# The opening of a two-layer backbone: raw modulation weights as TensorE's stationary side, tokens in four pieces

### What is the reference?

```python
mod = jax.nn.silu(c) @ w_mod[l] + b_mod[l]            # latent tokens
sh1, sc1, gt1, sh2, sc2, gt2 = jnp.split(mod[:, None, :], 6, axis=-1)
mod_c = jax.nn.silu(c_ctx) @ w_mod[l] + b_mod[l]      # context tokens
...
h = modulate(rms_norm(x, g_norm1[l]), sh1, sc1)       # h * (1 + scale) + shift
hc = modulate(rms_norm(xc, g_norm1[l]), csh1, csc1)
gq, gk, gv, dq, dk, dv, cu = project_heads(h @ w_in[l], *qk_gains, rope)
```

### What was edited?

Five things change together.

- In each group's products the 128x128 blocks of the raw weights are the stationary side and the two silu columns stream. The result is columns, four per group (`first_cols`), in four PSUM places; VectorE reads them from there. The row copies of ScalarE and the turns of TensorE are gone.
- The tokens are loaded in four pieces, after four weight groups instead of two, and ScalarE squares each piece as it lands. The last two groups are loaded after the first two projection tiles.
- TensorE takes the sums of the first normalisation after four groups; before, they stood after four groups and one pair of turns.
- VectorE first multiplies the tokens by the root alone (`bare`), and ScalarE makes the high part with gain and shift in one step. VectorE computes the gained and shifted value (`shifted`) and subtracts the high part (`low`): three operations per chunk instead of two.
- `FIRST` lies 8192 columns further up in SBUF. The first two weight splits of ScalarE stand before its work on the tokens.

```diff
-        with nc.sbuf_tensor("FIRST", [P, 2 * MOD_FIRST, KC * P], F32) as FIRST:
-            pass
+        with nc.sbuf_tensor("BELOW", [P, 2 * KC * TOK - 4 * D], F32):
+            with nc.sbuf_tensor("FIRST", [P, 2 * MOD_FIRST, KC * P], F32) as FIRST:
+                pass
...
+        def first_cols(n):
+            o = 512 * (n // 2 % 2)
+            return sco[n % 2][:, o:o + 4]
...
             first_groups(0)
-            sp.dma_start(X[:, :, :], xT).then_inc(S("x"), 16)
-            for i in range(1, MOD_FIRST // 2):
-                first_groups(i)
+            first_groups(1)
+            for i in range(4):
+                sp.dma_start(X[:, 2 * i:2 * i + 2, :], xT[:, 2 * i:2 * i + 2, :]).then_inc(S(f"x{i}"), 16)
+            first_groups(2)
...
                     if l == 0 and t == 2:
+                        first_groups(3)
...
-            def first_rows(n):
+            def weigh_first(n):
                 pe.wait_ge(S(f"f_load{n}"), 16)
-                if n >= 2:
-                    pe.wait_ge(S("f_row"), n - 1)
-                for k in range(KC):
-                    mm = nc.tensor.matmul(sco[0][0:2, 512 * (n % 2):512 * (n % 2) + MOD_GROUP], SC[:, k, :],
-                                          FIRST[:, 2 * n + k // 4, k % 4 * MOD_GROUP:(k % 4 + 1) * MOD_GROUP],
-                                          start=k == 0, stop=k == KC - 1)
+                if n >= 4:
+                    pe.wait_ge(S("f_sum"), n - 3)
+                for b in range(2):
+                    for k in range(KC):
+                        o = k % 4 * MOD_GROUP + b * P
+                        mm = nc.tensor.matmul(first_cols(n)[:, 2 * b:2 * b + 2], FIRST[:, 2 * n + k // 4, o:o + P], SC[:, k, :],
+                                              start=k == 0, stop=k == KC - 1)
                 mm.then_inc(S("f_full"), 1)
...
             for n in range(MOD_FIRST):
-                first_rows(n)
-                if n == 1:
+                if n == 4:
                     pe.wait_ge(S("consts"), 16)
-                if n == 3:
                     norm(0, 0, TOK)
-                for m in {1: (0, 1), 3: (2, 3), 6: (4, 5), 7: (6, 7)}.get(n, ()):
-                    first_turn(m)
+                weigh_first(n)
...
                     norm_root(n)
+                    hi()
+                    hi()
                     for j in range(KC):
-                        if j in (1, 3):
-                            hi()
-                        for r in {2: (4,), 3: (5,), 4: (6,), 5: (7,)}.get(j, ()):
-                            first_row(r)
-                        gained_hi(l, k, j, n)
+                        act.wait_ge(S("f_gain"), j // 2 + 1)
+                        act.wait_ge(S("xn"), j + 1)
+                        for a, w, s in norm_parts(n):
+                            fn(H[:, 0, j, a:a + w], MM[:, j, a:a + w], ACT.Identity, scale=A[:, l, k, j, s:s + 1],
+                               bias=MOD[:, l, SH1, j, s:s + 1], sem="ngh")
...
             for j in range(KC):
+                act.wait_ge(S(f"x{j // 2}"), 16)
                 fn(MM[:, j, :], X[:, j, :], ACT.Square, sem="nsq")
...
+                    def bare(j):
+                        tt(MM[:, j, 0:n], X[:, j, 0:n], R[:, 0:n], ALU.mult).then_inc(S("xn"), 1)
...
+                    def shifted(j):
+                        dve.wait_ge(S("f_gain"), j // 2 + 1)
+                        dve.wait_ge(S("xn"), j + 1)
+                        for a, w, s in norm_parts(n):
+                            nc.vector.tensor_scalar(X[:, j, a:a + w], MM[:, j, a:a + w], A[:, l, k, j, s:s + 1],
+                                                    MOD[:, l, SH1, j, s:s + 1], ALU.mult, ALU.add).then_inc(S("xsh"), 1)
...
+                    def low(j):
...
+                        tt(H[:, 1, j, 0:n], X[:, j, 0:n], H[:, 0, j, 0:n].bitcast(F32), ALU.subtract).then_inc(S("h_ready"), 1)
...
+                    bare(0)
+                    bare(1)
+                    shifted(0)
+                    for j in range(2, 5):
+                        bare(j)
+                        shifted(j - 1)
+                        low(j - 2)
+                    bare(5)
+                    low(3)
+                    bare(6)
+                    bare(7)
+                    for j in (4, 6):
+                        columns(j // 2)
+                        shifted(j)
+                        shifted(j + 1)
+                        low(j)
+                        low(j + 1)
```

More of the change, by code:

```diff
@@ L241, in build @@
         MROW = [R[0:4, 64 + MOD_GROUP * i:64 + MOD_GROUP * (i + 1)] for i in range(2)]
-        FROW = [G[0:2, 16 + 256 * i:16 + 256 * (i + 1)] for i in range(2)]
         first = [g for i in range(MOD_FIRST // 2) for g in (i, i + MOD_FIRST // 2)]
@@ L855, in norm @@
                     close_aux(nc.tensor.matmul(dst[:, 0:w], ONES, MM[:, KC - 1, a:a + w], start=False, stop=True))
-            def first_rows(n):
+            def weigh_first(n):
                 pe.wait_ge(S(f"f_load{n}"), 16)
-                if n >= 2:
-                    pe.wait_ge(S("f_row"), n - 1)
-                for k in range(KC):
-                    mm = nc.tensor.matmul(sco[0][0:2, 512 * (n % 2):512 * (n % 2) + MOD_GROUP], SC[:, k, :],
-                                          FIRST[:, 2 * n + k // 4, k % 4 * MOD_GROUP:(k % 4 + 1) * MOD_GROUP],
-                                          start=k == 0, stop=k == KC - 1)
-                mm.then_inc(S("f_full"), 1)
[L868 to L875, removed]
+                if n >= 4:
[5 more added lines that the diff above has]
+                                              start=k == 0, stop=k == KC - 1)
+                mm.then_inc(S("f_full"), 1)
             pe.wait_ge(S("silu_c"), 1)
             for n in range(MOD_FIRST):
-                first_rows(n)
-                if n == 1:
+                if n == 4:
                     pe.wait_ge(S("consts"), 16)
-                if n == 3:
                     norm(0, 0, TOK)
-                for m in {1: (0, 1), 3: (2, 3), 6: (4, 5), 7: (6, 7)}.get(n, ()):
-                    first_turn(m)
+                weigh_first(n)
             pe.wait_ge(S("scx"), 1)
@@ L1352, in _ @@
             fn(LM[:, 8:12], LM[:, 0:4], ACT.Exp, sem="lam_exp")
[L1354 to L1362, removed]
             for j in range(KC):
+                act.wait_ge(S(f"x{j // 2}"), 16)
                 fn(MM[:, j, :], X[:, j, :], ACT.Square, sem="nsq")
-            first_row(2)
-            first_row(3)
             for l in range(DEPTH):
@@ L1754, in first_sum @@
                 g = first[n]
-                dve.wait_ge(S("f_turned"), n + 1)
-                tt(MOD1[:, g * 4:g * 4 + 4], sco[1][:, 512 * (n % 2):512 * (n % 2) + 4], V[:, V_BMOD + g * 4:V_BMOD + g * 4 + 4],
+                dve.wait_ge(S("f_full"), n + 1)
+                tt(MOD1[:, g * 4:g * 4 + 4], first_cols(n), V[:, V_BMOD + g * 4:V_BMOD + g * 4 + 4],
                    ALU.add).then_inc(S("f_sum"), 1)
@@ L1803, in norm, with columns @@
                 if (l, k) == (0, 0):
[L1804 to L1813, removed]
+                    def bare(j):
+                        tt(MM[:, j, 0:n], X[:, j, 0:n], R[:, 0:n], ALU.mult).then_inc(S("xn"), 1)
+                    def columns(i):
+                        first_sum(2 * i)
+                        first_sum(2 * i + 1)
+                        first_gain(i)
+                    def shifted(j):
[5 more added lines that the diff above has]
+                    def low(j):
+                        pieces = len(norm_parts(n))
+                        c.step("ngh", pieces)
+                        dve.wait_ge(S("xsh"), pieces * (j + 1))
+                        dve.wait_ge(S("ngh"), c.at("ngh"))
+                        tt(H[:, 1, j, 0:n], X[:, j, 0:n], H[:, 0, j, 0:n].bitcast(F32), ALU.subtract).then_inc(S("h_ready"), 1)
[16 more added lines that the diff above has]
+                        low(j + 1)
                     return
```

### What did one profiled run look like?

One profiled execution on the slowest core, in us unless ns is written; L12 is line 12 of the kernel. 1 busy time (PEld: TensorE's weight loads), 2 busy tenths in 40 slices (PEclk: granted clock), 3 DMA queues, 4 the chain that ended last, 5 costly groups with the idle time before them and its releaser, 6 DMA issues.

```text
span 2511.4 us, 34741 instructions
## 1 busy us (share of the span) xinstructions
PE 2411.4 (96%) x13568; PEld 2171.6 (86%) x13568; DVE 1223.0 (49%) x1901; ACT 1114.2 (44%) x2219; POOL 999.6 (40%) x771
## 2 busy tenths in 40 slices
PE   7999999999989989999999998998999999999999
PEld 4888999889989989999999997777777877788887
DVE  5666677799943331111111126767878973311111
ACT  4666666542253253323322336656664253422222
POOL 2211122176555435555554542111224655444443
PEclk9999999999999999999999999999999999999999
DMA  6100111032223323333333322011112224233333
GB/s 247 43 26 26 34 43 43 18 103 86 75 94 118 121 65 112 118 107 112 114 107 98 118 71 89 26 43 34 43 40 70 93 87 137 81 99 99 95 97 96
DMA packets 117393, 209.07 MB, mean 83 GB/s; under 512 B 13680, under 2 KB 30320, under 8 KB 117104
## 3 DMA queue, kind: packets, MB, share of 16 engines
q1 hardware_dynamic: 117232, 206.86, 25.8%
HBM read 202.62 MB, written 4.19 MB: 82 GB/s over the span
## 4 chain that ended last, share of the span: by engine, by line
PE 51%; DVE 9%; ACT 3%; issue 2%; POOL 0%; DVEq 0%; ACTq 0%
PE acc L577 15%; PE acc L579 14%; PE acc L578 14%; DVE X L1674 4%; PE sco L699 2%; DVE RB L1551 1%; DVE M L1551 1%; ACT M L1006 1%; PE sco L749 1%; PE aux L762 1%; PE aux L577 1%; PE aux L578 1%; PE aux L579 1%; DVE NM L1594 1%; ACT RB L1006 1%
## 5 line engine op out<-in xcount | busy, mean ns | idle before, releaser
L499 POOL TENSOR_TENSOR WLO<-STG,WHI 128x512 fp32r<-128x512 f32 (+2 forms) x760 | 995.6, 1337 | 1493.4 <-ACT WHI L1002 1493.0
L577 PE MATMUL acc<-H,WHI 128*128 128x384 f32 (+2 forms) x1976 | 714.3, 361 | 19.7 <-DVE H L1780 12.1
L578 PE MATMUL acc<-H,WHI 128*128 128x384 f32 (+2 forms) x1976 | 696.4, 352 | 0.0
L579 PE MATMUL acc<-H,WLO 128*128 128x384 f32 (+2 forms) x1976 | 696.4, 352 | 0.0
L1002 ACT ACTIVATE WHI<-STG 128x512 fp32r<-128x512 f32 (+2 forms) x760 | 409.8, 591 | 488.9 <-PE acc L579 433.2
L577 PEld LDWEIGHTS acc<-H,WHI 128*128 128x128 f32 x1976 | 375.4, 190 | 49.2 <-issue 19.6
L579 PEld LDWEIGHTS acc<-H,WLO 128*128 128x128 f32 x1976 | 374.4, 189 | 25.7
L578 PEld LDWEIGHTS acc<-H,WHI 128*128 128x128 f32 x1976 | 375.6, 190 | 24.2
L1674 DVE SCALAR_TENSOR_TENSOR X<-U,WDW,X 128x783 f32<-128x783 f32 (+1 forms) x248 | 298.1, 1251 | 5.0 <-ACT X L1006 3.3
L577 PE MATMUL acc<-RB,WHI 128*128 128x384 f32 (+1 forms) x816 | 289.6, 355 | 5.8 <-DVE M L1551 5.4
L579 PE MATMUL acc<-RB,WLO 128*128 128x384 f32 (+1 forms) x816 | 287.7, 353 | 0.0
(11 more groups left out here) (134 smaller groups left out, 2924.8 us busy)
## 6 DMA issues: line engine op xcount, KB each, us to landing
STG<-in_w_fi SPq DMA_DIRECT2D x176, 256.0 KB, 2.9
STG<-in_w_mod SPq DMA_DIRECT2D x160, 256.0 KB, 2.7
STG<-in_w_in SPq DMA_DIRECT2D x104, 256.0 KB, 2.7
STG<-in_w_gate SPq DMA_DIRECT2D x96, 256.0 KB, 2.6
STG<-in_w_fo SPq DMA_DIRECT2D x64, 256.0 KB, 2.8
STG<-in_w_br SPq DMA_DIRECT2D x96, 128.0 KB, 2.1
FIRST<-in_w_mod SPq DMA_DIRECT2D x8, 1024.0 KB, 20.0
STG<-in_w_out SPq DMA_DIRECT2D x32, 256.0 KB, 2.9
```

What stands on the lines that cost most here:

```text
L499: nc.gpsimd.tensor_tensor(WLO[:, s, a:a + w], STG[:, g, a:a + w], WHI[:, s, a:a + w].bitcast(F32), ALU.subtract).then_inc(S("w_split"), 1)
L577: nc.tensor.matmul(dst, lh, rh, start=first, stop=False)
L578: nc.tensor.matmul(dst, lh, rl, start=False, stop=False)
L579: return nc.tensor.matmul(dst, ll, rh, start=False, stop=last)
```

### What were the times without the change?

| | before |
|---|---|
| median of 3 runs | 2515.21 us |
| profiled execution, its span | 2511.4 us |
| TensorE matmul busy | 2411.4 us (96%) |
| VectorE busy | 1223.0 us (49%) |
| ScalarE busy | 1114.2 us (44%) |
| GpSimd busy | 999.6 us (40%) |
| TensorE busy in the first 10 us | 0.00 us |
| TensorE busy from 40 to 50 us | 8.07 us |
| DMA share, 10 to 30 us | 0.98 and 1.02 |
| moved by DMA in 0 to 10, 10 to 20, 20 to 30, 30 to 40 us | 280, 416, 410, 294 GB/s |

### Faster or slower?

The kernel now needs 0.66% more time.

The changed kernel took 2529.98 us (median of 4 runs, 2528.61 to 2533.65) against 2513.77 us before (4 runs): ratio 1.0066, 95% interval 1.0048 to 1.0084, 16.2 us slower. The profiled execution has a span of 2526.8 us against 2511.4 us.

The account below looks back on a forecast made before the run. The prediction took a mixed chain in the opening (tokens, VectorE's scaling, TensorE's late groups) as the bound; with the pair ending at 59 us instead of 68, 9 us off 2515.2 gave 2506 us, range 2499 to 2518.

Parts of the forecast that it names:

- 9 us saved: Whole kernel: the pair ending at 59 us instead of 68 takes 9 us off 2515.2 us.
- What bounds the opening: Before the first projection pair: a mixed chain of tokens, VectorE and late groups; what it gives up should reach the end.
- Tokens and squares: Opening: tokens land at about 25.2 us instead of 20.07, last sums at 28 us, root at 31 us.
- The cost of a pass: Modulation groups: 0.11 us per 128-column load, so 32 passes cost at most 3.5 us per group, perhaps 2.5.
- The way to slower: Opening: full-cost loads or TensorE's lower clock; group 6 us, pair near 60 us, time 2525 us; chance of slower 0.16.
- The other reason: Modulation groups: a load costs its 0.19 us in full because nothing long streams over it; group 6 us.
- my own addition: Opening: four groups after the sums, from 29.5 us, end at 40 to 43 us; pair from 41 us.
- My 18 us for 96 products: First projection pair: 96 products at 0.19 us take 18 us, from 41 us to 59.

### Why was the prediction wrong?

Forecast were 2506 us and 9 us saved; measured were 2530 us and 16 us lost. Main cause, outright: with the raw weights stationary, the modulation takes 256 passes that load 128 columns and stream only two; with such passes TensorE's clock stays at its lower level or falls back to it, so each costs 0.214 us instead of 0.106 us, and the first projection pair starts at 67.64 us instead of 50.02 us. Putting only these products into the kernel before (with the weights where the change puts them) cost 16.1 us, as much as the full change, and 14.3 us of it were there when the pair started.

- **What bounds the opening.** I said that what the opening gives up should reach the end. It mostly did: 17.6 us at the pair, 15.4 us in the spans. But it isn't a rule. With eight products of 256 columns put ahead of the first group, the pair started 7.9 us earlier than in the changed kernel and the time was the same (2529.5 against 2530.0 us), as the clock's record behind 98 us was at 0.50 for 61.4 us instead of 41.0 us. The prediction had no term for this.
- **Tokens and squares.** I put the landing of the last tokens at 25.2 us and the last sums over the partitions at 28 us. The last two squares began at 25.58 us and the additions ended at 28.81 us, so the operands were there about when I said, and the loads cost nothing. The sums themselves began at 37.78 us, since TensorE was still in the first four groups.
- **The cost of a pass: the step that failed.** I wrote that "a group costs at most 3.5 us". The 0.11 us per pass behind it was the mean over 624 transposes, nearly all of them at the upper clock, and it is right for that clock: in the kernel with only the products changed, 32 passes took 3.40 us at a granted clock of 1.00. Then the clock fell to 0.50, under the passes themselves, and 95 passes took 19.90 us. A group cost 6.9 us in the changed kernel. The Trainium skill, in "TensorE: Matmul & The Clock Gate", section "LDWEIGHTS (loading the stationary operand)", has a load take its columns divided by 1.2, in ns, whatever the rows. For 128 columns that makes, as an estimate, 107 ns; the traces agree at the upper level, 0.106 us, and show twice that at the lower one.
- **The account of TensorE.** Its passes over the groups grew from 31.7 to 54.7 us, 23 us, and the four passes of the sums from 1.6 to 2.9 us, at the lower clock. Turns and idle time of about 6.5 us went away. That leaves the 17.6 us.
- **The way to slower.** I had named it, with two reasons: a load that costs its full 0.19 us, or the lower clock; either way 6 us per group, the pair near 60 us, 2525 us. It was the clock. The other reason was a misreading: about 0.19 us is the length of a load's record also at the upper level (192 ns), where the loads started 0.106 us apart. At the lower clock the cost is 6.9 us per group, and the time lay 5 us above this case and outside the range. I gave it 0.16. Nothing in the rows before shows what two-column passes do to the clock; what they did show is that this clock moves in the opening (9 passes in 3.4 us and then 17 in 3.2 us), so a cost taken at one level needed the other level beside it, with an even chance.
- **What the rest would have brought.** With half of the short passes left out, so that a group cost the assumed 3.4 us, the kernel took 2509.8 us, 5.5 us less than before by the medians (ratio 0.9983, 0.9966 to 1.0000). The pair started at 45.05 us, 5.0 us earlier than before, and the key sums came 4.0 us earlier, not 9. I had the pair at 41 us. Two of the missing 4 us are the sums, which began at 28.84 us, not 28, and took 2.90 us for four passes at the lower clock, so that the last four groups began at 31.53 us, not 29.5, and the root was ready at 33.3 us, not 31. The other two are in my own addition: four groups took 13.65 us, and a start at 41 us left them 11.5. The last microsecond is the pair's: for its first 5.5 us it ran at the lower clock (17 products in 5.3 us), where the pair before did so for 3.4 us. My 18 us for 96 products was too low for either kernel: 108 products stand before the key sums, which came 21.15 us behind the pair's first product before and 22.08 us here. VectorE took 25.6 us, not 22, but was done at 58.9 us, before the pair's last products near 66 us.

What stays open: with the old products put back into the changed kernel it took 2522.8 us, 7.3 us more than before by the medians (ratio 1.0023, 1.0013 to 1.0033). In the profiled executions 3.9 us of lag stand at the key sums, behind a wait of 4.40 us for a bias addition that only this mixture makes TensorE wait for; the lag at the end of the spans is 10.3 us, with more drops of the clock on the way. What brings those drops wasn't tested, nor why short passes that keep TensorE fully busy leave its clock low.

### What carries over to other kernels?

Count a product's passes and price each by a pass with the same load: here a load of 128 columns cost 0.106 us with two streamed columns and 0.11 us with 128, so with two columns the load is the cost. Saving the copies and turns around it was worth 6.5 us, against 23 us for the passes. Then ask what such passes do to TensorE's clock: a stretch that is full of short passes can be fully busy and still run at half speed, and it hands the lower clock on to the dense work behind it. Check the clock by the spacing of equal instructions, above all before the first recorded change. And follow a gain or a loss of the opening to later marks: what is won at the front can be lost again to later drops of the clock.

### What did the runs show of the hardware?

- TensorE was busy without a gap for 57 us (10.48 to 67.64 us), in 128-column loads with two streamed columns and four longer passes, and its passes kept the spacing of the lower clock (0.213 to 0.214 us). Raised before the first group by passes of 256 columns, the clock fell again 5.5 us into the short passes; with a product of 256 columns after every four short ones it was at 0.50 from 14.7 to 50 us.
- The Trainium skill, in "TensorE: Matmul & The Clock Gate", section "What's actually happening", sets the clock by how busy the engine has been, activity lifting the throttle. By that rule these uninterrupted passes would have raised the clock; the traces disagree, with 57 us at the lower level: what the records show as busy time wasn't enough.
- A float32 pass that loads 128 columns costs 0.106 us at 2.4 GHz and 0.209 to 0.214 us at 1.2 GHz, two streamed columns included.
- The dense products behind the short passes begin at the lower clock: they start 0.32 us apart up to 73.1 us and 0.17 us apart from then on.
- Drops of the clock far behind the change fall differently from kernel to kernel: at 495 us before, at 513 us after, at 99, 512, 525 and 713 us in the kernel with the old products put back. Between 98 and 2500 us they add up to 51.2, 41.0 and 61.4 us at 0.50. Two kernels whose key sums lay 8.5 us apart (81.16 and 89.70 us) ended within 0.6 us of each other (spans 2527.4 and 2526.8 us).
